# Second block's attentions by head pair with P normalised on GpSimd, rotation beside projections, and half units between the steps

## The edit

All output products (`w_out`, `w_ffn_out`, `w_out2`) get a mode "wide": 512 weight columns by at most four rows of 128, tokens stationary, one result per 128 tokens, added to X in one or two passes. In the second block, the grouped-query attention takes two heads and one tile of queries per step instead of one head and two tiles. P is multiplied by the reciprocal row sums on GpSimd before it is transposed (step N). V is stationary in P times V, so outputs come features first, the two heads on different output partitions, and are split at once into a high and a low part; their transposes go. Rotation runs beside the projections ahead of the neighbourhood attention; the keys are duplicated by the transposes. Fill units are cut in two (`in_two`, `rest`) and put at chosen steps. The gate's sigmoid becomes a tanh of half the argument with the halving folded in later. The first attention takes its largest tiles first; the first quad's expert weights get five further slots. Buffers move accordingly. The core of the diff:

```diff
+    ONCE = {n: at(f"ONCE{n}", kb, [P, 2048]) for n, kb in ((6, 36), (7, 44), (10, 197.5), (11, 181.5), (12, 189.5))}
...
+    SN = PB[:, :, :, M:]
...
+        nres = {"F": 2, "T": nt // 256, "wide": TT}[mode]
         sh = []
         for r in range(nres):
...
+        if split:
+            counts.update(res=1, evA=int(sh[0] == "act"), evD=int(sh[0] == "dve"))
         st = add("unit", counts, u=len(units), w=w, c0=c0, K=K, mode=mode, evac=evac, dst=dst, src=src,
-                 nt=nt, row0=row0, who=sh, r0=len(results), kw=kw)
+                 nt=nt, row0=row0, who=sh, r0=len(results), k0=k0, cols=512 if mode == "wide" else UC, kw=kw)
         units.append(st)
         take_banks(st)
+        st.now = (0,) if split else range(nres)
         return st
+    def rest(st):
+        more = add("rest", dict(res=1, evA=int(st.who[1] == "act"), evD=int(st.who[1] == "dve")), a=st)
+        more.now = (1,)
+        return more
+    def in_two(*args, **kw):
+        made = []
+        return [lambda: made.append(unit(*args, split=True, **kw)), lambda: rest(made[0])]
...
-        turn = (((s_step, 0), (w_step, 0), (t_step, 1), (c_step, 1), (o_step, 2)) if kind == "stick" else
-                ((c_step, 2), (s_step, 0), (o_step, 2), (x_step, 1), (t_step, 1)))
+            mine[i].o = add("O", dict(pv=1, o=1, ohi=int(kind != "stick")), a=mine[i])
+        turn = (((s_step, 0), (w_step, 0), (t_step, 1), (c_step, 1), (o_step, 2), (fill_step, 0)) if kind == "stick" else
+                ((s_step, 0), (x_step, 0), (t_step, 1), (c_step, 1), (n_step, 0), (fill_step, 0), (o_step, 1)))
...
     def out_half(j, h):
-        return unit(w_out[0], UC * j, 4, "T", "accX", src=("xl", "xa")[h], row0=512 * h)
-    fill = [lambda: queries(1), lambda: keys(1), lambda: qkv.append(vals(1)),
-            lambda: add("lsquare", dict(ysq=1), after=qkv[1]), norm_sum,
-            lambda: add("lsplit", dict(yhi=4, ylo=4), after=qkv[1])]
-    fill += [lambda j=j: out_half(j, 0) for j in range(4)]
+        return unit(w_out[0], 512 * j, 4, "wide", "accX", src=("xl", "xa")[h], row0=512 * h)
...
+    fill = {0: [lambda: queries(1)], 2: [lambda: keys(1)], 4: [lambda: qkv.append(vals(1))],
+            6: [lambda: add("lsquare", dict(ysq=1), after=qkv[1])], 7: [norm_sum],
+            9: [lambda: add("lsplit", dict(yhi=4, ylo=4), after=qkv[1])], 12: [lambda: out_half(0, 0)]}
     last = attention("stick", 4, 4, fill, lambda i: qkv[i // 8])
     rms(YT, YT, 512, after=last)
+    out_half(1, 0)
     tx(YT, XH[:, 4:8], XL[:, 4:8], 4, TT, scale=V_GATT, feeds="xa")
-    for j in range(4):
+    for j in range(2):
         out_half(j, 1)
     rms(X, XN, D, after=plan[-1])
     tx(XN, XH, XL, KT, TT, scale=V_GFFN, feeds="x")
     for f0, nf in ((0, 8), (8, 8), (16, 6)):
         for f in range(f0, f0 + nf):
             unit(w_ffn_in[0], P * f, KT, "F", "ffn", f=f - f0)
-        for j in range(4):
-            unit(w_ffn_out[0], UC * j, nf, "T", "accX", src="a", row0=P * f0)
+        for k0 in (0, 4):
+            for j in range(2):
+                unit(w_ffn_out[0], 512 * j, min(4, nf - k0), "wide", "accX", src="a", k0=k0, row0=P * (f0 + k0))
...
     for j in range(2):
         unit(win2, 1536 + UC * j, KT, "T", "copy", dst=lambda r, j=j: GQT[:, 2 * r:2 * r + 2, UC * j:UC * j + UC])
-    fill = [lambda: unit(win2, 2048, KT, "T", "copy", dst=lambda r: KVT[:, 2 * r:2 * r + 2, :])]
...
-    na_last = attention("na", 4, 4, fill, lambda i: band)
...
+    kvu = unit(win2, 2048, KT, "T", "copy", dst=lambda r: KVT[:, 2 * r:2 * r + 2, :])
+    def rope_tile(t):
+        add("rope", dict(rope=1, rxn=1, rope_p=1), half=t, after=kvu)
+    rope_tile(0)
+    whole(naq(0))
+    rope_tile(1)
+    whole(nak(0))
+    rope_tile(2)
+    whole(nav(0))
+    na_band()
+    rope_tile(3)
+    whole(naq(1))
+    small = pieces_of(nak(1), nav(1), memk(0), memk(1)) + [memv(0), memv(1)] + pieces_of(gate(0, 0))
...
+    slots = (0, 1, 2, 3, 4, 5, 6, 7, 8, 10, 12, 14)
+    fill = {i: [f] for i, f in zip(slots, small)}
+    fill[3].append(na_band)
+    na_last = attention("na", 4, 4, fill, lambda i: bands[i // 8])
+    tx(GQT, QG, None, 4, TT, f32=True, const=0.125, loose=True)
+    tx(KVT, KG, None, 2, TT, f32=True, twice=True, loose=True)
     gq = plan[-1]
-    fill = []
-    for j in range(1, 4):
-        fill += [gate(0, j), branch(0, j)]
-    gl = attention("gqa", 8, 2, fill, lambda i: gq)
-    tx(YN, YH2, YL2, 4, TT)
-    fill = [f for j in range(4) for f in (gate(1, j), branch(1, j))]
-    yn2 = plan[-1]
-    ml = attention("mem", 4, 2, fill, lambda i: yn2)
-    tx(YN, YH2, YL2, 4, TT)
+    whole(gqm(0))
+    small = pieces_of(gqm(1), branch(0, 0), *(f(0, j) for j in range(1, 4) for f in (gate, branch)))
+    gl = attention("gqa", 4, 4, {i: [f] for i, f in enumerate(small)}, lambda i: gq)
+    b0_last = units[-1]
+    small = pieces_of(*(f(1, j) for j in range(4) for f in (gate, branch)))
+    ml = attention("mem", 4, 2, {i: small[2 * i:2 * i + 2] for i in range(8)}, lambda i: gl)
...
     for j in range(4):
-        gate(2, j)()
-        branch(2, j)()
+        whole(gate(2, j))
+        whole(branch(2, j))
...
     add("msplit", dict(ms_hi=KT, ms_lo=KT), after=plan[-1])
-    for j in range(4):
-        unit(w_out2[0], UC * j, KT, "T", "mixX")
+    for k0 in (0, 4):
+        for j in range(2):
+            unit(w_out2[0], 512 * j, 4, "wide", "accX" if k0 else "mixX", k0=k0, row0=P * k0)
...
+    def features(a):
+        hi, lo = (YH3, YL3) if a.att == "gqa" else (YH2, YL2)
+        if a.att == "mem":
+            q = slice(2 * a.half * P, 2 * a.half * P + 2 * P)
+            return PV[:, 0:2 * P], hi[:, a.h, q], lo[:, a.h, q]
+        if a.att == "gqa":
+            q = slice(a.half * P, a.half * P + P)
+            return PV[:, 0:P], hi[:, a.h, q], lo[:, a.h, q]
+        hi, lo = (v[:, a.h, :].rearrange("p (r b c) -> p b c r", r=8, b=4)[:, a.half] for v in (hi, lo))
+        return PV[:, 0:P].rearrange("p (c r) -> p c r", c=16), hi, lo
...
-        for dup in range(2):
-            kd = KD[:, t, :].rearrange("p (g u c) -> p g u c", g=2, u=2)[:, :, dup, i::2]
-            ins = engine.tensor_tensor(kd, two[:, 0, 8:10], two[:, 1, 8:10], op)
-        return ins
+        kk = KVT[:, t, 0:128].rearrange("p (h c) -> p h c", h=2)
+        return engine.tensor_tensor(kk[:, :, i::2], two[:, 0, 8:10], two[:, 1, 8:10], op)
...
+                for n in ONCE:
+                    load(p, n, first)
...
+            elif st.kind == "N":
+                a, c = st.a, 24 + 2 * (st.a.n % 2)
+                pool.wait_ge(s["rcp"], st.end["rcp"])
+                for j in range(2):
+                    pb = PB[:, a.n % 2, j, :a.nkt[j] * P]
+                    ins = nc.gpsimd.tensor_scalar(pb, pb, ST[:, c + j:c + j + 1], 1.0, ALU.mult, ALU.mult)
+                ins.then_inc(s["pn"], 1)
...
                     ins = A(FG[:, st.kw["f"] % 2, :], bank[:, :], ACT.Silu)
                 elif st.evac == "gate":
-                    wait(act, "evD", st.at)
-                    ins = A(GT[:, r, :], bank[:, :], ACT.Sigmoid,
+                    wait(act, "evD", now.at)
+                    ins = A(GT[:, r, :], bank[:, :], ACT.Tanh, scale=0.5,
                             bias=vec(V_BG + 8 * st.kw["g"] + 2 * st.kw["j"] + r))
                 elif st.evac == "naq":
...
+            elif k == "O" and st.a.att != "stick":
+                src, hi, _ = features(st.a)
+                act.wait_ge(s["pv"], st.a.n + 1)
+                if st.a.att == "mem":
+                    wait(act, "res", b0_last.end)
+                A(hi, src, ACT.Copy).then_inc(s["ohi"], 1)
...
                 elif st.evac == "accX":
+                    dve.wait_ge(s["evD"], st.at["evD"])
                     V.tensor_tensor(xs, shaped(st, bank), xs, ALU.add).then_inc(s["evD"], 1)
+                    if st is last_mix:
+                        dve.wait_ge(s["evD"], res_shares[n][1])
+                        layer_norm_stats(link, (r,))
...
+            src, hi, lo = features(a)
+            dve.wait_ge(s["ohi"], a.o.end["ohi"])
+            V.tensor_tensor(lo, src, hi.bitcast(F32), ALU.subtract).then_inc(s["o"], 1)
+        def reciprocals(st):
+            n = st.a.n
             c = 2 * (n % 2)
...
-            dve.wait_ge(s["o"], n)
-            link(V.reciprocal(ST[:, 24:26], ST[:, 20 + c:22 + c]))
-            dve.wait_ge(s["pv"], n + 1)
-            for j in range(2):
-                ins = V.tensor_scalar(y[:, a.qt[j], dv * a.hs[j]:dv * a.hs[j] + dv], PV[:, P * j:P * j + dv],
-                                      ST[:, 24 + j:25 + j], None, ALU.mult)
-            ins.then_inc(s["o"], 1)
+            wait(dve, "pn", st.at, 1)
+            V.reciprocal(ST[:, 24 + c:26 + c], ST[:, 20 + c:22 + c]).then_inc(s["rcp"], 1)
...
+                elif st.mode == "wide":
+                    t = slice(r * P, r * P + P)
+                    for k in range(st.K):
+                        tile_there(st.k0 + k)
```

(167 more changed lines are left out.)

149 lines of the change are left out of this document (59 added, 90 removed).

## What the kernel has to compute

```python
# first block
y = concat(rms_norm(gelu(lru_g) * rg_lru(conv(lru_x))), rms_norm(stick_breaking_attention(q, k, v)))
x = x + y @ w_out                                     # 1024 x 1024
g, u = split(rms_norm(x) @ w_ffn_in)                  # 1024 x 2 * 2816
x = rms_norm(x + (silu(g) * u) @ w_ffn_out)           # 2816 x 1024
# second block
q_na, k_na, v_na, q_g, k_g, v_g, q_m, gate_logits = split(x @ w_in_2)
y_na  = neighbourhood_attention(q_na, k_na, v_na)     # 8 heads of 64, 256 keys per tile of queries
y_gqa = gqa_attention(rope(rms(q_g)), rope(rms(k_g)), v_g)   # 8 query heads, 2 key heads of 64, 512 keys
y_mem = memory_attention(q_m, mem @ w_mk, mem @ w_mv) # 4 heads of 128, 256 memory tokens
merged = sum_g sigmoid(gate_logits_g + b_gate_g) * (y_g @ w_branch_g)
x = layer_norm(ALPHA * x + merged @ w_out_2)
x = layer_norm(ALPHA * x + expert_choice_ffn(x))      # 16 experts, 64 tokens each
```

## The kernel as it stood

| | before |
|---|---|
| median of 3 runs | 1898.61 us (1893.41 to 1901.03) |
| profiled execution, time / span | 1918.54 us / 1916.7 us |
| PE busy | 1693.8 us, 88% of the span |
| DVE / ACT / POOL busy | 750.1 / 535.3 / 57.4 us |
| chain that ended last, by engine | PE 75%, DMA 10%, DVE 7%, issue 4%, ACT 3% |
| mean granted TensorE clock | 0.93 |
| DMA | 308.03 MB, mean 161 GB/s |

### Its profile

The page is one execution under the profiler, slowest core; times in us unless marked ns, Lnnn a source line. Parts: engine busy times, 40 slices in busy tenths (PEclk is TensorE's granted clock), DMA queues, the critical chain, the costliest instruction groups (busy, mean ns, idle before and its releaser), DMA issues.

```text
span 1916.7 us, 22621 instructions
## 1 busy us (share of the span) xinstructions
PE 1693.8 (88%) x8966; PEld 1243.1 (65%) x8966; DVE 750.1 (39%) x1198; ACT 535.3 (28%) x799; POOL 57.4 (3%) x84
## 2 busy tenths in 40 slices
PE   5979878999999989998799989899388899999994
PEld 4667767888898878887566667779343433434332
DVE  3455644333333342377433343333713132222325
ACT  4254334222212242244233234321211121112111
POOL 2000000000000010101100000000200000000000
PEclk9989779999999999999787799999689999999998
DMA  5110103323323253422100112235059999999993
GB/s 200 66 56 23 34 30 103 88 88 93 106 89 88 74 163 94 132 67 100 44 24 32 34 34 67 71 106 198 29 226 418 415 404 417 401 418 416 415 419 147
DMA packets 154111, 308.03 MB, mean 161 GB/s; under 512 B 8160, under 2 KB 117088, under 8 KB 137632
## 3 DMA queue, kind: packets, MB, share of 16 engines
q1 hardware_dynamic: 149888, 294.74, 41.4%
q0 software_dynamic: 3696, 11.12, 1.9%
q10 hardware_dynamic: 432, 0.81, 0.1%
HBM read 300.35 MB, written 4.56 MB: 159 GB/s over the span
## 4 chain that ended last, share of the span: by engine, by line
PE 75%; DMA 10%; DVE 7%; issue 4%; ACT 3%; SPq 0%; ACTq 0%; DVEq 0%
PE bank L1463 10%; PE bank L1464 10%; PE bank L1465 10%; PE bank L865 10%; DMA RING<-w_gu 6%; PE bank L1472 6%; PE bank L1473 5%; PE bank L1474 5%; PE bank L1603 4%; DMA RING<-w_down 3%; PE bank L1504 3%; PE bank L1593 2%; PE bank L844 2%; PE bank L845 1%; PE bank L1556 1%
## 5 line engine op out<-in xcount | busy, mean ns | idle before, releaser
L1463 PE MATMUL bank<-XH,WH 128*128 128x512 f32 x768 | 306.4, 399 | 28.1 <-issue 15.1
L1464 PE MATMUL bank<-XL,WH 128*128 128x512 f32 x768 | 303.4, 395 | 0.0
L1465 PE MATMUL bank<-XH,WL 128*128 128x512 f32 x768 | 303.2, 395 | 0.0
L1172 DVE TENSOR_TENSOR WL<-RAW,WH 128x2048 fp32r<-128x2048 f32 (+2 forms) x95 | 194.5, 2047 | 153.7 <-ACT WH L1011 153.3
L865 PE MATMUL bank<-RING,XS 128*64 128x512 f32 x512 | 231.5, 600 | 20.6 <-DMA RING<-w_gu 9.5
L866 PE MATMUL bank<-RING,XS 128*64 128x512 f32 x512 | 231.7, 600 | 0.0
L1011 ACT ACTIVATE WH<-RAW 128x2048 fp32r<-128x2048 f32 (+2 forms) x95 | 162.7, 1712 | 185.4 <-PE bank L1474 150.2
L1463 PEld LDWEIGHTS bank<-XH,WH 128*128 128x128 f32 x768 | 147.3, 192 | 62.1 <-issue 27.2
L865 PEld LDWEIGHTS bank<-RING,XS 128*64 128x64 f32 x512 | 66.4, 137 | 157.5 <-issue 152.0
L1465 PEld LDWEIGHTS bank<-XH,WL 128*128 128x128 f32 x768 | 146.9, 191 | 31.3
L1464 PEld LDWEIGHTS bank<-XL,WH 128*128 128x128 f32 x768 | 147.2, 192 | 30.7 <-issue 0.2
(11 more groups left out here) (273 smaller groups left out, 2484.9 us busy)
## 6 DMA issues: line engine op xcount, KB each, us to landing
RING<-w_gu SPq DMA_DIRECT2D x128, 1024.0 KB, 14.4
RING<-w_down SPq DMA_DIRECT2D x64, 1024.0 KB, 12.8
RAW<-w_in SPq DMA_DIRECT2D x66, 512.0 KB, 4.6
RAW<-w_ffn_in SPq DMA_DIRECT2D x44, 512.0 KB, 5.1
RAW<-w_ffn_out SPq DMA_DIRECT2D x16, 512.0 KB, 4.1
RAW<-w_branch SPq DMA_DIRECT2D x24, 256.0 KB, 2.9
RAW<-w_out SPq DMA_DIRECT2D x16, 256.0 KB, 2.9
RAW<-w_memkv SPq DMA_DIRECT2D x8, 512.0 KB, 4.5
```

Source lines behind the costliest of these rows:

```text
L1172: V.tensor_tensor(WL[:, u % 2, :n], RAW[:, u % 2, :n], WH[:, u % 2, :n].bitcast(F32), ALU.subtract).then_inc(s["w_lo"], 1)
L1463: T.matmul(bank[:, :st.nt], wh[:, k, c], hi, start=k == 0, stop=False)
L1464: T.matmul(bank[:, :st.nt], wh[:, k, c], lo, start=False, stop=False)
L1465: ins = T.matmul(bank[:, :st.nt], wl[:, k, c], hi, start=False, stop=k == st.K - 1)
```

## Expected

TensorE was taken to set the pace up to the expert stage. Output products 36, second block's attentions 95, expert slots 11 and norm gap 5 sum to 147 us off 1898.6: about 1752 us, range 1705 to 1805.

## Timing with the edit

New time over old: 0.9543, so faster.

The changed kernel takes 1815.09 us (median of 4, 1813.16 to 1816.92) against 1899.82 us (median of 4, 1893.41 to 1915.14): a ratio of 0.9543, 95% interval 0.9485 to 0.9601. It is 85 us faster, where 147 us were forecast. The rows of before come from an execution of 1918.54 us, some 20 us over its median, so the two profiled executions lie 104 us apart (spans 1916.7 and 1812.8 us).

A forecast was written before the change was run, and what follows sets the result against it.

The forecast's parts named there:

- Pairing of heads: Second block's grouped-query attention: 16 steps save about 1 us each on scores, as much again on P times V; 32 us.
- Full clock through a dense half unit in every step: Grouped-query attention stretch, clock 0.80 before: full clock alone worth 33 us, 25 counted with a dense half unit per step.
- Rotation beside projections and no output transposes: Second block's rotation stretch, 17.6 of 68 us idle: rotation moves beside projections, three output transposes go; 30 us.
- Wide output products: Three stages bound by TensorE: 912 wide matmuls replace 1,824 narrow ones, 0.265 - 0.226 us each; about 36 us.
- Five more expert weight slots: Expert stage: five more slots of 1.05 MB, loaded ahead, spare up to 13.8 us at 379 GB/s; 11 counted.
- The gap at the first attention's norm: First attention's norm: filling the gap there gains 5 us.
- The base of the sum: Whole kernel: the summed gain of 147 us was taken off 1898.6 us, giving about 1752 us.
- Normalising P on GpSimd: Attention steps: costs little, 1042 ns for 1,024 columns, so about 1 us a step, behind a half unit.
- The strongest way to slower: In-order ScalarE and VectorE hold evictions behind the next chain, 4 us in 40 steps, about 1912 us; chance of slower 0.03.

## Afterwards

### Why the prediction was right in its direction and wrong in its size

The main cause of the gain is the second block's grouped-query attention, as forecast. Between the first projection of that block and the output product the profile shrank from 583.2 to 508.5 us, 74.7 of the 104 us between the two profiled executions. The attention's own stretch went from 172 to 119 us with two more units in it (some 16 us), about 69 us; the memory attention and the last gates behind it went from some 166 to 151 us, and what lies ahead of it lost some 10 us (below). How much of this is due to the profiled execution of the kernel before, 20 us over its median, no run shows. With three of its parts put back together (one head and two query tiles per step, whole units with thinned fill, transposed P stationary) the kernel took 1864.97 us, 50 of the 85 us. The two largest misses against the 147 us that were forecast are the way up to this attention, by the estimates below some 40 us, and the wide output products, some 17.

- **Pairing of heads, two per step on different halves of the partitions, 32 us forecast: the mechanism right, the size 26.6.** With pairing alone undone the kernel took 1841.65 us, 26.6 us more, about half from scores (18.1 to 31.7 us of TensorE) and half from P times V (17.5 to 30.6 us).
- **Full clock through a dense half unit in every step, 25 us: the clock came, the reason held only in part.** The granted clock of the attention went from 0.80 to 1.00. With whole units in every other step it was 0.97, about 5 us lost in three short falls; with pairing undone as well it was 1.00, and still 1.00 with the fill thinned to the old density. Once P times V was also turned back to transposed P stationary it was 0.95. So the half units alone are not what lifted it from 0.80. Whole units alone cost 16.8 us, and mostly for another reason: without half units TensorE waited 15.2 us for the copy of the transposed P and not 3.9.
- **Rotation beside projections and no output transposes, 30 us: the step that failed most.** From the second block's first projection to the first scores of the grouped-query attention the kernel before took 245.1 us (703.52 to 948.58) and the changed kernel 239.0 (687.89 to 926.86), but the kernel before had by then done two units more (72 wide matmuls, some 16 us). By this estimate the rotation and the neighbourhood attention lost 10 us where a gain was forecast. The term saw the idle time that goes, and not that the copies of V into its band change queues, from GpSimd's to the sync engine's, ahead of the next weight load, and become two sets of 16 in place of one. The sync engine waited twice for V's eviction, up to 22.5 us, and then took 10.3 and 11.4 us to start the copies; the weights behind them came late, and TensorE idled 8 us before one unit and up to 16 us in the neighbourhood attention. With the copies put one weight load later on the same queue the kernel took 1794.71 us: their place cost 20 us. The same way to the first scores then took 215.1 us, some 14 us better than before the change, and 22.3 us of short waits for the copy of the transposed P stay in the second block.
- **Wide output products (512 weight columns per matmul in place of 256), 36 us: the mechanism right, the term mis-sized.** The forecast took 0.039 us per pair of narrow matmuls that a wide one replaces. Its narrow cost of 0.1325 us was a window's length over its count, and the window held 2.3 us in which TensorE waited between the two products, a wait that stays after the change. One second and one first product of the feed-forward took 137.14 us before (399.64 to 536.78) and 133.10 us after (393.97 to 527.07), 4.0 us for 192 pairs, about 0.02 us a pair: by this estimate the 912 pairs give some 19 us. A wide matmul costs what was forecast, 46.74/206 = 0.227 us.
- **Five more expert weight slots, 11 us:** the experts and the last norm gained 9.7 us; no run takes the slots alone away.
- **The gap at the first attention's norm, 5 us: the gap went, the time mostly did not.** TensorE's wait of 6.5 us for the normed output is gone, yet the start of the kernel up to the feed-forward gained only 5.8 us, its wide output product included. The granted clock between 160 and 240 us, in the first attention, was 0.74 against 0.85 before, about 9 us at full clock; why, no run shows. New in the chain is the load of the row of gains for the block's last norm (3.93 us), but only 0.6 us of it came on top of the squares and the root that run beside it.
- **The base of the sum.** The costs and idle times were read from an execution of 1918.54 us and their sum was taken off a median of 1898.6. The kernel before ranges from 1893 to 1919 us, and its time goes with the clock: 1899.35 us at a mean granted clock of 0.938, 1919.01 us at 0.929. The stretches of the two traces add up to 104 us; against the median 85 are left.
- **Normalising P on GpSimd, about 1 us a step:** in the grouped-query attention 724 ns per 512 columns, two of them a step, so 1.4 us, in no wait of TensorE from the projections to the output product.

The strongest way to slower that was named, 4 us of stall in each of 40 steps behind in-order ScalarE and VectorE, was seen in one place only: 36.0 us of waits for the copy of the transposed P, 32.1 of them in the neighbourhood attention and some 14 of them (36.0 - 22.3) for the late weights that ScalarE waited for first.

On the orientation of P times V, the Trainium skill, "TensorEngine Tiling (Array Packing)", When to Use Tiling, advises to swap stationary and moving operand and tile by columns where the moving side has at most 64. The traces agree: a step's P times V took 1.02 us in the changed kernel, and 1.97 us before at its faster times. The gain is in the two heads side by side: with V stationary but one head per step it was 30.6/16 = 1.9 us. The two pieces of the chains, after and before:

```profile
1000.58 1.02 PE bank L1722 x16
```

```profile
999.11 1.97 PE bank L1603 x16
```

The Trainium skill, "DMA: Bandwidth & Descriptors", Issuing engines are not separate DMA queues, holds that starting DMAs from several engines saves only the sequencer's time to start them, usually small beside the transfer. Here the measurement differs: that time was not small, some 0.6 us for each copy against 2.0 us from its start to its landing, so 16 copies held the next weights back by 10.3 and 11.4 us, behind the issuing engine's own wait for V. Taking wait and starts out of the weights' way was worth 20 us; how the two share it no run shows.

Open: why the clock fell to 0.80 and not 0.95 before (the old order, with the second score matmul between the transposes and P times V, wasn't tried), what lowered it in the first attention; and how the remaining 37 us between the kernel with the three parts put back (1864.97 us) and the kernel before (1902.07 us in the same comparison) divide; the traces give some 19 to the wide products and 9.7 to the expert slots.

### What to carry to other kernels

When a transfer moves to another engine's queue, read what that engine must wait for before it can start it, and what stands behind it in program order; a copy that waits for a result belongs behind the loads that wait for nothing, and a set of many small copies costs its queue the time of starting each. Cut the fill so that every step of a software pipeline has a dense piece: here the chain of a step set most of what an empty step cost. Take a cost per instruction from a stretch without its idle edges, and check whether the profiled execution is a typical one before its rows are taken off a median.

### What the runs showed of the hardware

TensorE can be busy without a break and still be granted half its clock. In the kernel before, an attention stretch without a dense unit had TensorE busy for 20 of 20 us at a clock of 0.50, the 1.2 GHz level, and its steps took about double: 2.00 against 1.05 us for scores, 3.60 against 1.97 us for P times V. Between the last unit and the fall TensorE had waited 0.21 and 0.18 us only. The window, and two pieces of the chain in it:

```profile
1020.00:1040.00 20.00, 20.00 (x63) 13.09 (x62) 6.61 (x23) 5.67 (x11) 0.00 (x0) 0.50 0.00 1
```

```profile
1021.35 2.00 PE bank L1504 x2
1023.35 3.60 PE bank L1603 x16
```

Idle time alone does not explain that: with V stationary and six whole units over the 16 steps, as before, the clock stayed at 1.00 although TensorE was idle for 9.5 of 125 us, and with transposed P stationary instead it was 0.83 in a stretch where TensorE was busy for 19.99 of 20 us, right behind a wait of 1.06 us. Both runs had the same ten waits for the copy of the transposed P, 10.6 us together. Nor is it the orientation alone: with V stationary, paired heads and whole units in every other step the clock fell to 0.50 three times, for some 3 us each.
